# RWKV key preparation: the last six of fourteen parts moved from prompt attention to the decode stage

**Trace summary.** One profiled execution on the slowest core, in us unless ns is written; L12 is line 12 of the kernel. 1 busy time (PEld: TensorE's weight loads), 2 busy tenths in 40 slices (PEclk: granted clock), 3 DMA queues, 4 the chain that ended last, 5 costly groups with the idle time before them and its releaser, 6 DMA issues.

```text
span 2859.6 us, 52601 instructions
## 1 busy us (share of the span) xinstructions
PE 2603.5 (91%) x22567; PEld 2466.2 (86%) x22567; DVE 1410.7 (49%) x2053; ACT 847.6 (30%) x1516; POOL 34.3 (1%) x36
## 2 busy tenths in 40 slices
PE   7999999988878799999989999998787797999998
PEld 6999998876647689999989999898666587899998
DVE  3444237746745554443264442475576455644423
ACT  4222223124321242222242222322433113422222
POOL 0000000000000000000000000000100000000000
PEclk9999999987788899999999999999777698999999
DMA  3333334230020123333323333251300102233232
GB/s 101 93 91 91 91 97 106 67 99 6 1 59 3 46 67 88 95 88 89 90 74 90 93 87 94 82 123 43 97 1 18 42 4 75 67 89 95 86 95 71
DMA packets 409310, 206.85 MB, mean 72 GB/s; under 512 B 51476, under 2 KB 407614, under 8 KB 409072
## 3 DMA queue, kind: packets, MB, share of 16 engines
q1 hardware_dynamic: 409152, 204.55, 25.2%
HBM read 197.86 MB, written 11.30 MB: 73 GB/s over the span
## 4 chain that ended last, share of the span: by engine, by line
PE 81%; DVE 13%; ACT 4%; issue 1%; DMA 0%; DVEq 0%; SPq 0%; ACTq 0%
PE ps L546 19%; PE ps L550 19%; PE ps L547 19%; PE ps L1405 3%; PE ps L288 2%; PE ps L321 2%; PE ps L1289 2%; PE ps L1391 2%; PE ps L322 1%; PE ps L323 1%; PE ps L361 1%; PE ps L1849 1%; DVE rstd L456 1%; PE ps L1374 1%; ACT big L1419 1%
## 5 line engine op out<-in xcount | busy, mean ns | idle before, releaser
L546 PE MATMUL ps<-xnH,wH 128*128 128x260 f32 x3232 | 847.2, 283 | 8.3 <-DVE wL L535 4.9
L547 PE MATMUL ps<-xnL,wH 128*128 128x260 f32 x3232 | 841.5, 282 | 0.0
L550 PE MATMUL ps<-xnH,wL 128*128 128x260 f32 x3232 | 650.6, 283 | 0.0
L546 PEld LDWEIGHTS ps<-xnH,wH 128*128 128x128 f32 x3232 | 610.6, 189 | 12.1 <-ACT rstd L401 5.9
L547 PEld LDWEIGHTS ps<-xnL,wH 128*128 128x128 f32 x3232 | 608.2, 188 | 0.3
L535 DVE TENSOR_TENSOR wL<-nat,wH 128x1024 fp32r<-128x1024 f32 (+1 forms) x332 | 389.2, 1194 | 424.1 <-ACT wH L531 423.8
L550 PEld LDWEIGHTS ps<-xnH,wL 128*128 128x128 f32 x3232 | 498.0, 188 | 0.0
L531 ACT ACTIVATE wH<-nat 128x1024 fp32r<-128x1024 f32 (+1 forms) x332 | 342.5, 1034 | 393.5 <-DMA nat<-in_ffn_down 181.2
L547 PE MATMUL ps<-actL,wH 128*128 128x260 f32 x1296 | 338.7, 283 | 0.0
L546 PE MATMUL ps<-actH,wH 128*128 128x260 f32 x1296 | 338.7, 283 | 0.0
L550 PE MATMUL ps<-actH,wL 128*128 128x260 f32 x1296 | 261.0, 282 | 0.0
(11 more groups left out here) (357 smaller groups left out, 3501.9 us busy)
## 6 DMA issues: line engine op xcount, KB each, us to landing
nat<-in_ffn_gate SPq DMA_DIRECT2D x88, 512.0 KB, 3.7
nat<-in_ffn_up SPq DMA_DIRECT2D x88, 512.0 KB, 3.7
nat<-in_ffn_down SPq DMA_DIRECT2D x64, 512.0 KB, 3.6
nat<-in_w_in SPq DMA_DIRECT2D x36, 512.0 KB, 3.7
nat<-in_ffn_down SPq DMA_DIRECT2D x32, 384.0 KB, 3.2
big<-in_cmp_w SPq DMA_DIRECT2D x8, 512.0 KB, 7.8
nat<-in_w_in SPq DMA_DIRECT2D x16, 256.0 KB, 3.3
nat<-in_w_out SPq DMA_DIRECT2D x32, 128.0 KB, 2.9
```

Source lines behind the costliest of these rows:

```text
L546: pe.matmul(out, wH[:, slot(u), k, :], xh[:, k0 + k, t], start=first and k == 0, stop=False)
L547: pe.matmul(out, wH[:, slot(u), k, :], xl[:, k0 + k, t], start=False, stop=False)
L550: ins = pe.matmul(out, wL[:, slot(u), k, :], xh[:, k0 + k, t], start=False, stop=last and k == nk - 1)
```

**Old kernel.**

- median of 3 runs: 2862.74 us (2860.33 to 2881.55)
- the profiled execution: 2861.4 us, span 2859.6 us
- PE busy: 2603.5 us, 91%
- DVE busy: 1410.7 us, 49%
- ACT busy: 847.6 us, 30%
- mean granted clock of TensorE: 0.937
- prompt attention, unit 12 to unit 25, layer 0: about 728 to 798 us
- decode stage, layer 0: about 798 to 873 us

**Reference program.**

```
w_log = -softplus(-(w0 + tanh(wd) @ w2)) - 0.5
decay = exp(-exp(w_log))
a  = sigmoid(a0 + ad @ a2)
kk = k * rw_kk;  kk = kk / max(sqrt(sum(kk * kk)), 1e-12)
k  = k * (1 + (a - 1) * rw_ka)
S  = S * w + (S @ -kk) (kk * a)^T + v k^T       # one token after the other
o  = S @ r
```

**Modification.**

`RW_KEY_PARTS` goes from 14 to 8, so units 12 to 17 of prompt attention carry no part any more. The six parts are called in the decode stage, two at each branch, before DVE's wait for that branch's scores: the two running products at br = 0 (after the first spread), two reciprocals at br = 1 (after the prompt's output is put into `merged`), two at br = 2. The instructions are the same in number and shape, and the lists of PE, ACT, POOL and SP are unchanged.

```diff
@@ dve_decode
                 if br == 1:
                     dve_prompt_out(dve, T, link)
+                for part in range(2):
+                    dve_rw_keys(dve, T, link, 8 + 2 * br + part)
                 dve.wait_ge(S("ds_ready"), at("ds_ready", br + 1))
@@
-        RW_KEY_UNIT, RW_KEY_PARTS = 4, 14
+        RW_KEY_UNIT, RW_KEY_PARTS = 4, 8
```

**Predicted.** PE was taken as the bound, 91% busy, with DVE's work costing only where PE waits for it. Gains of 7.13 us less 0.25 a layer, 13.8 in two layers, gave 2848 us from the median; range 2837 to 2858.

**Effect.** Change in run time: -0.51%.

The changed kernel takes 2852.66 us (median of 7 runs, 2848.14 to 2853.23), beside 2863.55 for the kernel before in the same runs: a ratio of 0.9949, 95% interval 0.9926 to 0.9971. It is faster by 0.5%, 10.9 us, inside the range, with four fifths of the 13.8 us forecast. A second measurement (tenth experiment) gave 0.9967, 0.9947 to 0.9987. The profiled execution took 2853.07 us with a span of 2851.3.

A forecast was written before the change was run, and what follows sets the result against it.

The forecast's parts named there:

- Unit 12, 0: Prompt attention, first scan block: moving it gains 0 us, upper end 0.68, since nothing reaches the chain of waits.
- Unit 13, 1.67: Prompt attention, second scan block: all its time comes back, values(14) starting 1.67 us earlier per layer.
- Unit 14, 1.4 for the clock: values(14) finishes before the clock falls and its transposes have begun: 1.4 us a layer saved, bounds 0 and 1.7.
- Units 14 to 16, 0: Three reciprocals, about 1.76 us of DVE each, are hidden behind PE at half clock: moving them gains 0.
- Unit 17, 1.76: Last reciprocal, on the chain ahead of a PE idle time of 2.83 us: moving it gains 1.76 a layer.
- Unit 18, 2.3: Shorter wait before values(18) keeps full clock there: 2.3 us a layer, ends 1.3 and 2.8, or 0 if it falls.
- The decode stage, 0.25 lost: At br = 0 two scans slightly outlast DVE's 3.13 us wait, losing 0.25 a layer; br = 1 and 2 cost 0.
- The sum: Attention gains of 7.13 us less 0.25 in the decode stage: 6.9 a layer, 13.8 in two layers.
- B: Rival: only the two bare pieces return, as much half clock as before; 6.4 us in all, 2855; chance 0.22.
- C: Rival: the clock does not fall at unit 14, units 14 to 16 run faster; 23 us in all, 2838; chance 0.13.
- D: Rival, slower: the clock falls in units 22 and 23, where it holds today; 2866, or 2873; chance 0.08.
- E: Rival: gains cancel for another reason, such as half-clock stretches growing in the decode stage; 2861 give or take 4; chance 0.07.

The follow-up runs named there:

- tenth experiment: The changed kernel measured and profiled once more, nothing altered; 2853.15 us, ratio 0.9967 to the kernel before.
- experiment 3: Against the changed kernel, the first scan block stays in unit 12 and only the other five parts are moved; 2857.13 us, ratio 0.9974 to the kernel before.
- experiment 1: Against the changed kernel, only unit 17's reciprocal is moved, to br = 2; the other five stay in units 12 to 16; 2867.15 us, ratio 1.0016 to before.
- experiment 2: Against the changed kernel, both scans stay in units 12 and 13, only the four reciprocals are moved; 2864.11 us, ratio 1.0012 to the kernel before.
- experiment 4: Against the changed kernel, all six parts are placed at br = 0 instead of two per branch; 2864.88 us, ratio 1.0005 to the kernel before.
- the seventh: Against the changed kernel, thirteen parts placed anew over units 7, 12, 14, 15, 16 and the decode branches; 2850.38 us, ratio 0.9958 to the kernel before.
- experiment 10: The changed kernel measured again, nothing altered, on one chip beside two kernels with useless matmuls; 2853.15 us, ratio 0.9967 to the kernel before.
- experiment 5: The changed kernel plus one useless matmul in PE's wait of unit 14; 2853.83 us, ratio 0.9971 to the kernel before.
- experiment 12: Against the kernel before, parts unmoved, useless matmuls added in PE's waits of units 14, 22, 23, 24 and the decode stage; 2861.29 us, ratio 0.9992.

**Why the prediction was right.**

**Unit 12, 0.** Right: experiment 3 leaves the scan there and B is the same. But the 0.68 that PE waited before values(13) did come free, and went into the next wait, 2.09 in place of the 1.35 I named (with the scan left in unit 12, layer 0 of experiment 3, it was 1.34).

**Unit 13, 1.67.** Right: values(12) to values(14) went from 9.82 to 8.14.

**Unit 14, 1.4 for the clock.** Values(14) to values(18) went from 24.69 to 21.34, 3.35, of which 1.76 is unit 17's reciprocal: 1.6 remains. Right in mechanism, within its bounds.

**Units 14 to 16, 0.** Right: experiments 1 and 2 differ by three reciprocals and by 0.2 us.

**Unit 17, 1.76.** Right: experiment 1 against before, values(14) to values(18), 24.69 to 22.88, 1.8.

**Unit 18, 2.3.** Too small, and outside its bounds: the step from values(18) to values(19) fell from 6.82 to 3.87, 2.95, where I had 1.3 to 2.8. I took the step at full clock as 4.5, halfway to a unit whose combine holds DVE; DVE was ready in time here. Nor was the step from 19 to 20, 4.04, the least: the trace of before has one of 3.87, from values(20) to values(21):

```profile
775.02 2.00 PE L1405 MATMUL ps<-fT,wks 128*128 128x64 f32 x16
...
778.89 2.00 PE L1405 MATMUL ps<-fT,wks 128*128 128x64 f32 x16
```

This term, with 0.2 more in unit 14, lifts B from the forecast 7.13 to 8.0.

**The decode stage, 0.25 lost.** Too small: 0.9. The scans are not the cause. In experiment 2 nothing stands at br = 0, and D still took 78.3; the first state product came 9.44 after values(25), 9.13 before and 9.57 after. PE's matmul there took 3.78 throughout at half clock in place of 3.47, so the scans account for 0.13 and the clock for the rest: in experiment 2 the other 0.44 lies in later work of PE that is the same and took longer (the transposes of the prompt's output 3.66 instead of 3.29, those of the keys of br = 2 3.64 instead of 3.37). One sign of the forecast failed with it: the first state product still follows PE, by 0.22, and not DVE's own maximum. The covers at br = 1 and 2 were as priced, and experiment 4 shows what the work costs without them: 7.3 expected, 7.7 against before.

**The sum.** The stretches that the change touches give 14.2, forecast 13.8. That they meet so closely is in part luck: B came out 0.9 a layer better and D 0.65 worse. The median gave 10.9 and 9.2. What the prediction left out is that the clock in unchanged stretches differs from one execution to the next. Stretch A is the same list in all kernels but the seventh; in the 26 layers of their profiles it took 77.6 or 77.7 fourteen times, 80.5 to 80.9 six times and 84.4 to 84.6 six times. A gain of 7 a layer is as large as that, and the runs of one kernel spread by as much (2850 to 2865 in experiment 10).

**The rivals.** B is ruled out in the changed kernel, by values(18) at 2.00. C did not happen there, but its mechanism exists: experiment 5 gave 13.2 in B where C's terms come to 11.7. It agrees with the rule of the Trainium skill (TensorE: Matmul & The Clock Gate, "HAM oscillation — how this bites in real kernels") that waits between bursts throw the clock back: shortening that one wait from 2.09 to 1.03 kept it up through units 14 to 22. D did not happen in the changed kernel either, but its place was right: in experiment 5, with B at full clock, the clock fell in unit 23, and took 3.2 in C and 4.8 in D. E's mechanism, more half clock in the decode stage, is most of the 0.9 that D lost; it took a tenth of B's gain.

What decides whether the clock falls at a given wait stays open: in the ten kernels without a filler there, a wait of 1.55 to 1.62 before values(23) passed in 14 of 20 layers, and in the other six the clock was at half within 2.1 us of the start of values(23).

**What to carry to other kernels.**

Price a moved instruction by the wait it lengthens on the engine that bounds, not by its duration: of 10.4 us of DVE work a layer, two instruction groups with 3.4 us gave all of the 8.0 that B gained, 3.4 by their own length and 4.6 by the matmul clock that the shorter waits kept up. Then look past the stretch: a gain that moves later work against the clock can be returned there, so a result of this size is read stage by stage from several traces, and from a median of many runs. A useless matmul kept the clock up here where it left a wait of 1.03 and not where it left 1.93, and the clock then fell at a later wait until fillers stood there too. And a wait counted as cover is as long as the clock makes it: DVE's at br = 0 is 3.13 where PE's matmul takes 3.47, and 1.65 in experiment 12, where it takes 1.98 at full clock.

**What the runs showed of the hardware.**

In the kernel before, the granted clock was at 0.50 from 739.7 us on the earlier trace rows and came back to 1.00 near 756.8, and PE was busy without a gap all that time and on to 761:

```profile
756.00:758.00 2.00, 2.00 (x11) 0.92 (x9) 1.86 (x6) 0.36 (x1) 0.00 (x0) 0.81 0.00 0
758.00:760.00 2.00, 2.00 (x19) 1.93 (x18) 1.97 (x2) 0.00 (x0) 0.00 (x0) 1.00 0.00 0
```

So 17 us of unbroken values, transposes and scores went by at half before it rose, and it rose within unbroken work too. My rows ended at 756, and what I read from them, that unbroken work does not raise the clock, is more than they show. In experiment 5 the same units ran at 1.00 throughout.

Stretch A, the same list, took about 77.6, 80.7 or 84.5 us. It was at half clock for 41.0 us in all fourteen of the shortest and for 58.0 or 64.9 in the six longest. In the six between it was so for 37.5 to 51.2 us, so there the length of the half-clock time alone does not give the difference; that the places where it lies do is likely, but not shown.
